# Moving the softmax factors back into the attention loop, unpadded prompt transposes and another order of the weight splits, in a one-core encoder layer

## The chip, the cores and the metric

The kernel runs on one core of one Trainium2 chip. The metric is the time of one execution in microseconds, as the device counts it. The core has TensorE (matrix products, its weight loads listed apart as PEld), VectorE (DVE), ScalarE (ACT), GpSimd (POOL) and SyncE (SP), which issues most of the DMAs. Each engine runs its own stream in order and waits on semaphores.

## The reference

One encoder layer on two sequences: a sample of 1024 tokens and a prompt of 512, width 1024. The kernel treats them as one array of 1536 tokens.

```python
proj = x @ w_in                       # [u | q_lat | kv_lat | k_rope]
pool_out = _pool_mixer(...)           # window means of u, times w_pool, times pool_scale
sc = (q_nope @ k_nope.T + q_rope @ k_rope.T) * scale
p  = jax.nn.softmax(sc, axis=-1)      # 8 heads; keys of the same sequence
o  = p @ v
mix = concatenate([pool_out, attn_out]) @ w_o
x = LN(alpha * x + mix)
aff = softmax(x @ w_router)           # 16 experts
gate, idx = top_k(aff.T, cap)         # 128 sample rows and 64 prompt rows per expert
h  = silu(xe @ w_gate) * (xe @ w_up)
out[idx] += (h @ w_down) * gate
x = LN(alpha * x + out)
```

## The kernel before

All is float32. A large product is made of three (or two) products in the faster fp32r format: each operand is split into hi (rounded, by ScalarE) and lo (the rest, by VectorE subtracting), and hi*hi, hi*lo and lo*hi are added up in PSUM (`three_passes`, L74).

There are four phases, each a block in which the engines run their own programs, with a barrier between blocks: A projects, B is attention, C is the output product with the first layer norm, the router and the top-k, D are the experts with the last layer norm.

**Phase B** (`phase_attention`, L527). A loop over 4 pairs of heads; each pair has 6 blocks (two heads by two sample halves and the prompt) and in them 20 steps. A step computes scores (PE), the row maximum (`maximum`, DVE), the exponential with the row sum (`exponent`, ACT), the transposes of the probabilities (`transpose_probs`, PE), and their hi and lo parts (`round_probsT`, ACT; `rest_probsT`, DVE). Two tiles of 128 queries make a unit, 12 to a pair, 48 in all. For a unit `outputs` (L1020, PE) multiplies with v_hi and v_lo at once into the one bank `ps_o`: partitions 0 to 63 hold the hi part, 64 to 127 the lo part. `copy_low` (L796, ACT) moves the lo part, `divide` (L912, DVE) adds both into `o_out`, and the semaphore `o_added` releases `ps_o` for the next unit and the store by SyncE. The result isn't yet divided by the row sums: the reciprocals (L905) are kept in `inv_sum` and stored once a head to the scratch array `inv`, a float to a row (L697).

**Phase C** (`phase_mix`, L1096). A loop over 12 tiles of 128 tokens. SyncE's `load_mix` loads the pooled part, the attention part and, twice, the stored factors spread over 64 partitions (L1186). VectorE's `scale_attention` (L1311) multiplies, then the split and W_o's product follow. The eight slices of W_o are loaded, rounded and split at the start; tile 0's product follows their splits.

**Phase D** (`phase_experts`, L1641). A loop over 16 experts. GpSimd gathers 128 sample rows and 64 prompt rows by index. `turn_pair` (L1906, PE) transposes them, in four pairs of 128 columns, each behind a quarter of the previous expert's down products; the sample's transposes (L1917) and the prompt's (L1918) alternate, and the prompt's tile has 128 rows, of which the upper 64 are zeroed once (L1724). `gate_up` runs over four slices f of the hidden width: a gate product into `ps_g`, an up product into `ps_u`, one bank each. For a slice ScalarE copies the rest of the gate (g2), rounds h of the slice before (`round_h`), applies Silu, copies the rest of the up product (u2), and rounds one chunk of weights (`split`, L1786); VectorE adds the gate (g), splits h of the slice before, takes the lo part of one chunk (`split`, L1847), adds the up product (u) and multiplies (h). An expert's weights are six chunks of 1 MB: 0 and 2 gate, 1 and 3 up, 4 and 5 down. TensorE may start the next gate product when g is added, the next up product when u is added:

```python
pe.wait_ge(lo_done, N_CHUNKS * e + UP[f // 2] + 1)
pe.wait_ge(u_added, 4 * e + f)
gate_or_up(ps_u, UP[f // 2], f, u_done)
```

Of the kernel before, what the change touches and what calls it, by code (L numbers as in the profile page):

```python
# [18 lines left out]
P = 128  # L19
D = 1024  # L20
# [506 lines left out]
def phase_attention(nc, ident, dram):  # L527

    with ExitStack() as ctx:
# [25 lines left out]
        def o_cols(unit):  # L555

            return slice(unit % 2 * 2 * P, (unit % 2 + 1) * 2 * P)

# [3 lines left out]

        def tile_of(n):

            b, tiles = steps[n]
            return slice(b % 3 * 4 + tiles[0], b % 3 * 4 + tiles[-1] + 1)

        def half_place(n, h):
# [17 lines left out]
        row_sum, inv_sum = m.sb("row_sum", [P, 4]), m.sb("inv_sum", [P, 2, N_TILES])  # L586
# [4 lines left out]
        o_low = m.sb("o_low", [V_DIM, 2 * P])  # L591
# [24 lines left out]
        o_done, inv_done, o_low_copied, o_added = (  # L616
            m.sem("b_" + x) for x in ("o_done", "inv_done", "o_low_copied", "o_added"))
        inv_stored = [m.sem(f"b_inv_stored{h}") for h in range(2)]
# [36 lines left out]
        def _(sp):  # L655
# [24 lines left out]
            def step(i, last=False):  # L680
# [6 lines left out]
                for b in range(BLOCKS):  # L687
# [3 lines left out]
                    sp.wait_ge(o_added, UNITS * i + 2 * b + 2)  # L691
                    sp.dma_start(dram["mixT"][rows, blk * BLK:(blk + 1) * BLK], o_out[:, b % 2, :]).then_inc(o_stored[b % 2], 16)
                    if blk == 2:
                        sp.wait_ge(inv_done, STEPS * i + last_step[2 * b + 1] + 1)
                        of_head = dram["inv"][bass.ds(2 * i + head if last else sp.snap(2 * i + head), 1), :]
                        with nc.allow_non_contiguous_dma("a float per row, once a head"):
                            sp.dma_start(of_head.rearrange("h (t p) -> p (h t)", p=P), inv_sum[:, head, :]).then_inc(inv_stored[head], 16)  # L697
# [4 lines left out]
            for s in range(2):  # L702
                sp.wait_ge(o_stored[s], 16 * 3 * PAIRS)
                sp.wait_ge(inv_stored[s], 16 * PAIRS)
# [146 lines left out]
        def _(dve):  # L851
# [48 lines left out]
            def rest_probsT(i, n):  # L900
                unit, tiles = unit_of[n], slice(steps[n][1][0], steps[n][1][-1] + 1)
                dve.wait_ge(exp_done, STEPS * i + n + 1)
                if n in (0, first_step[3]):
                    dve.wait_ge(inv_stored[n > 0], 16 * i)
                nc.vector.reciprocal(inv_sum[:, steps[n][0] // 3, tile_of(n)], row_sum[:, tiles]).then_inc(inv_done, 1)  # L905
# [70 lines left out]
        def _(pe):  # L976
# [43 lines left out]
            def outputs(i, unit, part=0):  # L1020
# [5 lines left out]
                pe.wait_ge(o_added, UNITS * i + unit)  # L1026
                parts = 2 if unit in SPLIT else 1
                for k in range(part * nk // parts, (part + 1) * nk // parts):
                    both = v_parts[:, start // P + k, head, :, :].rearrange("p a v -> p (a v)")
                    nc.tensor.matmul(ps_o[:, 0:2 * P], both, pT_hi[unit % 2][:, k, :], start=k == 0, stop=False)  # L1030
                    last = nc.tensor.matmul(ps_o[:, 0:2 * P], both, pT_lo[unit % 2][:, k, :], start=False, stop=k == nk - 1)  # L1031
                if part == parts - 1:
                    last.then_inc(o_done, 1)
# [62 lines left out]
def phase_mix(nc, ident, dram, route, experts):  # L1096

    with ExitStack() as ctx:
# [6 lines left out]
        mix_raw, inv_rows = m.sb("mix_raw", [P, 2, 4, P]), m.sb("inv_rows", [P, 2, 4, P])  # L1105
# [28 lines left out]
        inv_loaded, mix_scaled = [m.sem(f"c_inv_loaded{s}") for s in range(2)], m.sem("c_mix_scaled")  # L1134
# [43 lines left out]
        def _(sp):  # L1178
            def load_mix(s, slot):
# [80 lines left out]
        def _(act):  # L1260
            def round_attention(s, slot):
                act.wait_ge(mix_scaled, s + 1)
# [47 lines left out]
        def _(dve):  # L1310
            def scale_attention(s, slot):  # L1311
# [19 lines left out]
            for n, k in enumerate(K_ORDER):  # L1331
                dve.wait_ge(w_hi_done, n + 1)
                if n == 4:
                    scale_attention(1, 1)
# [306 lines left out]
def phase_experts(nc, ident, dram, route, experts):  # L1641

    with ExitStack() as ctx:
# [141 lines left out]
        def _(act):  # L1785
# [277 lines left out]
```

## Time and profile before

| | |
|---|---|
| three runs | 1458.57, 1462.76, 1463.04 us (median 1462.76) |
| profiled execution | 1458.57 us, its span from first to last instruction 1456.6 us |
| mean granted TensorE clock | 0.929 |
| busy share of the span | PE 83%, DVE 67%, ACT 49%, POOL 28% |
| phase A | to about 225 us |
| phase B | to about 655 us |
| phase C | to about 909 us, the last 80 us of it mostly top-k on VectorE |
| phase D | to about 1375 us, then the last layer norm |

The span is the stretch that the profile covers; the execution's own time is 2 us longer. Times in the profile are in us from the start of the span unless marked ns. A busy share is an average over stages that different engines limit, so each stage has to be read by itself: which engine has no gaps in it, and whom it waits for where it has. A duration of TensorE is that of one instruction from its start to its modelled end; its instructions overlap, so what one costs in a stream is the distance between starts.

### The profile page before, as it was taken

Reading aid. Unit: us, or ns where it says so; the run is one execution under the profiler, and the core shown is the slowest. Engines: PE = TensorE matmul, PEld = TensorE weight load, DVE = VectorE, ACT = ScalarE, POOL = GpSimd, SP = SyncE. Lnnn points to the kernel's source line nnn. Section 1 sums busy time; section 2 is a strip of 40 time slices with the busy share of each in tenths; the row PEclk is TensorE's granted clock in tenths of the full one; section 3 lists DMA queues with packets and bytes.
Section 4 is the critical chain, followed back from the end, with each engine's and each line's share of the span. In section 5 each row is a group of like instructions: output and inputs, shape, how many; then the busy total and the mean of one; then the engine's idle time right before and its main releaser. Section 6 shows DMA issues by size and latency. Waiting matters only on the chain. (4 is left out here: it accounts for less than half of the span.)

```text
span 1456.6 us, 22197 instructions
## 1 busy us (share of the span) xinstructions
PE 1205.3 (83%) x7370; PEld 1076.0 (74%) x7370; DVE 976.4 (67%) x1541; ACT 712.1 (49%) x1218; POOL 411.6 (28%) x456
## 2 busy tenths in 40 slices
PE   3999994598898998966999950799999999999910
PEld 3989993477687776855888840799999999999910
DVE  7555525778777787855554599477777777777645
ACT  4222224466666676743222212476667666766523
POOL 2332300564400000000222215134333433343158
PEclk9999997799999999987999975799999999999965
DMA  7333327223400100009544440688888898889355
GB/s 270 110 108 108 109 81 239 98 84 64 83 11 11 39 9 8 11 12 290 180 145 158 162 177 0 225 260 271 273 276 259 266 285 271 258 268 279 100 182 186
DMA packets 160236, 226.79 MB, mean 156 GB/s; under 512 B 25153, under 2 KB 125249, under 8 KB 160193
## 3 DMA queue, kind: packets, MB, share of 16 engines
q1 hardware_dynamic: 150336, 191.64, 40.4%
q0 software_dynamic: 9856, 34.61, 9.7%
q8 instruction: 23, 0.38, 0.1%
q14 instruction: 21, 0.16, 0.0%
HBM read 171.12 MB, written 55.10 MB: 155 GB/s over the span
## 5 line engine op out<-in xcount | busy, mean ns | idle before, releaser
L1849 DVE TENSOR_TENSOR w_lo<-w_raw,w_hi 128x2048 fp32r<-128x2048 f32 x92 | 210.0, 2282 | 0.0
L1796 ACT ACTIVATE w_hi<-w_raw 128x2048 fp32r<-128x2048 f32 x92 | 175.8, 1911 | 0.0
L1929 PE MATMUL ps_gate<-xT_hi_lo,w_hi 128*128 128x384 f32 x448 | 132.3, 359 | 1.4 <-DVE xT_hi_lo L1854 1.4
L1929 PE MATMUL ps_up<-xT_hi_lo,w_hi 128*128 128x384 f32 x448 | 130.6, 355 | 0.0
L1706 POOL TENSOR_TENSOR d_wait_carrier<-d_zero 128x1 f32<-128x1 f32 x78 | 36.4, 467 | 291.0 <-PE ps_xT L1918 150.9
L783 ACT ACTIVATE pT_hi<-ps_probsT 128x512 fp32r<-128x512 f32 x160 | 86.9, 596 | 59.5 <-PE ps_probsT L1016 59.4
L792 ACT ACTIVATE probs<-ps_scores,neg_max 128x1024 f32<-128x1024 f32 (+1 forms) x96 | 93.2, 974 | 43.4 <-DVE neg_max L897 42.6
L1930 PE MATMUL ps_gate<-xT_hi_lo,w_lo 128*128 128x192 f32 x448 | 112.9, 252 | 0.0
L1930 PE MATMUL ps_up<-xT_hi_lo,w_lo 128*128 128x192 f32 x448 | 112.3, 251 | 0.0
L897 DVE TENSOR_REDUCE neg_max<-ps_scores 128x1 f32<-128x1024 f32 (+1 forms) x80 | 97.0, 1213 | 21.2 <-PE ps_scores L78 21.2
L909 DVE TENSOR_TENSOR pT_lo<-ps_probsT,pT_hi 128x512 fp32r<-128x512 f32 x160 | 101.3, 672 | 4.9 <-ACT pT_hi L783 4.9
L1030 PE MATMUL ps_o<-pT_hi,v_hi_lo 128*128 128x256 f32 x320 | 84.9, 298 | 19.8 <-DVE v_hi_lo L929 11.4
L1016 PE MATMUL ps_probsT<-ident,probs 128*128 128x128 f32 x640 | 85.0, 276 | 16.8 <-DVE pT_lo L909 8.8
L1016 PEld LDWEIGHTS ps_probsT<-ident,probs 128*128 128x128 f32 x640 | 72.3, 141 | 35.2 <-DVE pT_lo L909 23.4
L1929 PEld LDWEIGHTS ps_gate<-xT_hi_lo,w_hi 128*128 128x128 f32 x448 | 85.3, 190 | 2.3 <-issue 1.7
L1930 PEld LDWEIGHTS ps_gate<-xT_hi_lo,w_lo 128*128 128x128 f32 x448 | 86.4, 193 | 0.6
L1930 PEld LDWEIGHTS ps_up<-xT_hi_lo,w_lo 128*128 128x128 f32 x448 | 85.4, 191 | 0.0
L1929 PEld LDWEIGHTS ps_up<-xT_hi_lo,w_hi 128*128 128x128 f32 x448 | 84.4, 188 | 0.0
L76 PE MATMUL ps_mix<-w_hi,mix_hi 128*128 128x512 f32 x192 | 79.3, 413 | 5.7 <-DVE w_lo L1335 5.7
L1031 PE MATMUL ps_o<-pT_lo,v_hi_lo 128*128 128x256 f32 x320 | 80.7, 285 | 0.0
L1030 PEld LDWEIGHTS ps_o<-pT_hi,v_hi_lo 128*128 128x128 f32 x320 | 61.4, 192 | 24.2 <-issue 10.0
L76 PE MATMUL ps_scores<-k_hi,q_hi 128*128 128x512 f32 x160 | 66.9, 418 | 11.9 <-DVE q_lo L891 9.7
(256 smaller groups left out, 3505.5 us busy)
## 6 DMA issues: line engine op xcount, KB each, us to landing
w_raw<-in_w_gate SPq DMA_DIRECT2D x32, 1024.0 KB, 8.4
w_raw<-in_w_up SPq DMA_DIRECT2D x32, 1024.0 KB, 10.4
w_raw<-in_w_down SPq DMA_DIRECT2D x32, 1024.0 KB, 6.9
scratch_x<-x SPq DMA_DIRECT2D x24, 512.0 KB, 4.8
x_again<-scratch_x SPq DMA_DIRECT2D x12, 512.0 KB, 3.4
scratch_acc<-acc_out SPq DMA_DIRECT2D x12, 512.0 KB, 3.1
w_raw<-scratch_acc SPq DMA_DIRECT2D x12, 512.0 KB, 3.9
w_in_raw<-in_w_in SPq DMA_DIRECT2D x8, 592.0 KB, 8.7
```

What stands on the lines that cost most here:

```text
L76: nc.tensor.matmul(out, a_hi, b_hi, start=first, stop=False)
L783: act.activation(pT_hi[unit % 2][half_place(n, h)], ps_t[h][:, :].rearrange("p (k t) -> p k t", t=P), ACT.Copy).then_inc(t_hi_done, 1)
L792: last = act.activation(probs[:, n % 2, x * width:(x + 1) * width], ps_s[n % 2][:, x * width:(x + 1) * width], ACT.Exp, bias=neg_max[:, n ...
L897: nc.vector.tensor_reduce(neg_max[:, n % 2, 0:count], ps_s[n % 2][:, :].rearrange("p (x c) -> p x c", x=count), op=ALU.max, axis=AX.X, neg ...
L909: nc.vector.tensor_tensor(pT_lo[unit % 2][at], ps_t[h][:, :].rearrange("p (k t) -> p k t", t=P), f32(pT_hi[unit % 2][at]), ALU.subtract).t ...
L1016: last = nc.tensor.transpose(ps_t[h][:, k * P:(k + 1) * P], probs[:, n % 2, (4 * h + k) * P:(4 * h + k + 1) * P], ident[:, :])
L1030: nc.tensor.matmul(ps_o[:, 0:2 * P], both, pT_hi[unit % 2][:, k, :], start=k == 0, stop=False)
L1031: last = nc.tensor.matmul(ps_o[:, 0:2 * P], both, pT_lo[unit % 2][:, k, :], start=False, stop=k == nk - 1)
L1796: act.activation(w_hi[c][:, :], raw[:, c, :], ACT.Copy).then_inc(hi_done, 1)
L1849: nc.vector.tensor_tensor(w_lo[c][:, :], raw[:, c, :], f32(w_hi[c][:, :]), ALU.subtract).then_inc(lo_done, 1)
L1929: nc.tensor.matmul(ps[:, 0:2 * N], w_hi[chunk][:, at], xT[:, k, :], start=k == 0, stop=False)
L1930: nc.tensor.matmul(ps[:, 0:N], w_lo[chunk][:, at], xT[:, k, 0:N], start=False, stop=False)
```

## The change

In phase B each unit gets two more products: a column of `inv_sum`, spread to 64 columns, times the identity, which puts the factors of 128 queries on 64 partitions into the free half of `ps_o`. `divide` adds the two parts into `o_sum`, waits for that, and multiplies it with the factors from PSUM into `o_out`; the semaphore `o_scaled` takes the place of `o_added`. The scratch array `inv`, its stores, its loads and `scale_attention` are gone. In phase D the prompt's tile has 64 rows and its transposes are 64 rows by 64 columns of the identity; the memset is gone, and the transposed rows lie closer in PSUM. ScalarE rounds a chunk ahead of the Silu instead of behind the copy of the up product. VectorE takes the lo part of the chunk that ScalarE rounds in the same slice (4, 5, then 0, 1 of the next expert, and 2, 3 among the transposed rows), where it took the one before it.

```diff
@@ phase B, SyncE @@
-                    sp.wait_ge(o_added, UNITS * i + 2 * b + 2)
+                    sp.wait_ge(o_scaled, UNITS * i + 2 * b + 2)
...
-                    if blk == 2:
-                        sp.wait_ge(inv_done, STEPS * i + last_step[2 * b + 1] + 1)
-                        of_head = dram["inv"][bass.ds(2 * i + head if last else sp.snap(2 * i + head), 1), :]
...
-                            sp.dma_start(of_head.rearrange("h (t p) -> p (h t)", p=P), inv_sum[:, head, :]).then_inc(inv_stored[head], 16)
@@ phase B, VectorE @@
-                nc.vector.reciprocal(inv_sum[:, steps[n][0] // 3, tile_of(n)], row_sum[:, tiles]).then_inc(inv_done, 1)
+                nc.vector.reciprocal(inv_sum[:, tiles], row_sum[:, tiles]).then_inc(inv_done, 1)
...
                 dve.wait_ge(o_low_copied, UNITS * i + unit + 1)
+                nc.vector.tensor_tensor(o_sum[:, :], ps_o[0:V_DIM, 0:2 * P], o_low[:, :], ALU.add).then_inc(o_added, 1)
                 dve.wait_ge(o_stored[b % 2], 16 * (3 * i + b // 2))
-                nc.vector.tensor_tensor(o_out[:, b % 2, o_cols(unit)], ps_o[0:V_DIM, 0:2 * P], o_low[:, :], ALU.add).then_inc(o_added, 1)
+                dve.wait_ge(o_added, UNITS * i + unit + 1)
+                nc.vector.tensor_tensor(o_out[:, b % 2, (unit % 2) * 2 * P:(unit % 2 + 1) * 2 * P], o_sum[:, :],
+                                        ps_o[0:V_DIM, 2 * P:4 * P], ALU.mult).then_inc(o_scaled, 1)
@@ phase B, TensorE @@
-                pe.wait_ge(o_added, UNITS * i + unit)
+                pe.wait_ge(o_scaled, UNITS * i + unit)
...
+                pe.wait_ge(inv_done, STEPS * i + last_step[unit] + 1)
+                for x in range(2):
+                    at = unit % 2 * 2 + x
+                    last = nc.tensor.matmul(ps_o[0:V_DIM, (2 + x) * P:(3 + x) * P], inv_sum[:, at:at + 1].to_broadcast([P, V_DIM]),
+                                            ident[:, :], start=True, stop=True)
+                last.then_inc(o_done, 1)
@@ phase C @@
-                for half in range(2):
-                    of_heads = dram["inv"].rearrange("(k h) t -> h k t", h=2)[half, :, cols]
-                    sp.dma_start(inv_rows[half * V_DIM:(half + 1) * V_DIM, slot, :, :],
-                                 of_heads.partition_broadcast(V_DIM)).then_inc(inv_loaded[slot], 16)
...
-            def scale_attention(s, slot):
...
-                nc.vector.tensor_tensor(mix_raw[:, slot, :, :], mix_raw[:, slot, :, :], inv_rows[:, slot, :, :], ALU.mult).then_inc(mix_scaled, 1)
@@ phase D, GpSimd @@
-            pool.memset(x_rows_p[:, :], 0.0).then_inc(zeroed, 1)
@@ phase D, ScalarE @@
                         round_h(e, f - 1)
+                    if f < 2:
+                        split(e, 4 + f, reuse=not first)
+                    elif not last:
+                        split(e + 1, f - 2)
                     act.wait_ge(g_added, 4 * e + f + 1)
...
                     act.activation(u2[:, f % 2, :], ps_u[:, N:2 * N], ACT.Copy).then_inc(u2_copied, 1)
-                    if f < 2:
-                        split(e, 4 + f, reuse=not first)
-                    elif not last:
-                        split(e + 1, f - 2)
@@ phase D, VectorE @@
-                    if f == 0 and not first:
-                        split(e, 3)
-                    elif f in (1, 2):
-                        split(e, 3 + f)
-                    elif f == 3 and not last:
-                        split(e + 1, 0)
+                    if f < 2:
+                        split(e, 4 + f)
+                    elif not last:
+                        split(e + 1, f - 2)
...
-                    split(e + 1, 1)
+                    split(e + 1, 2)
                     rest_x(e + 1, 2)
                     rest_x(e + 1, 3)
-                    split(e + 1, 2)
+                    split(e + 1, 3)
@@ phase D, TensorE @@
-                    nc.tensor.transpose(ps_turn[pair][:, k, 0:P], x_rows[:, src], ident[:, :])
-                    last = nc.tensor.transpose(ps_turn[pair][:, k, P:2 * P], x_rows_p[:, src], ident[:, :])
+                    nc.tensor.transpose(ps_turn[pair][:, k * N:k * N + CS], x_rows[:, src], ident[:, :])
+                    last = nc.tensor.transpose(ps_turn[pair][:, k * N + CS:(k + 1) * N], x_rows_p[:, src], ident[0:CP, 0:CP])
```

## Rows read from the trace of the kernel before

**Rows 1.** Busy time by stage; columns: stretch, length, PE, PEld, DVE, ACT, POOL, clock, DMA, GB/s.
```profile
285.00:644.00 359.00, 322.75 (x1964) 275.21 (x1964) 279.67 (x465) 237.06 (x459) 56.45 (x48) 0.99 0.17 38
...
657.00:685.00 28.00, 17.66 (x68) 14.45 (x69) 14.32 (x16) 10.41 (x12) 0.34 (x3) 0.69 1.03 325
...
920.00:1375.00 455.00, 453.64 (x2860) 425.02 (x2861) 336.65 (x481) 306.31 (x436) 161.67 (x227) 0.99 0.83 259
```

**Rows 2.** TensorE's waits in the attention loop: total, times, longest.
```profile
PE ps_o L1030 <- DVE o_out L917: 8.4, 7, 3.3
```

**Rows 3.** TensorE's timeline in a mix step: start, duration, instruction.
```profile
717.40 0.39 PE L78 MATMUL ps_mix<-w_hi,mix_lo 128*128 128x512 f32 x1
717.72 1.92 PE L1484 MATMUL ps_router<-x1T,w_router 128*16 128x128 f32 x16
719.57 1.16 PE L1455 MATMUL ps_x1T<-d,w_pool 128*128 128x128 f32 x8
```

**Rows 4.** TensorE's timeline around one pair of expert transposes, and next expert.
```profile
1001.40 0.39 PE L76 MATMUL ps_y_sample<-w_hi,hT_hi_lo 128*128 128x512 f32 x1
...
1002.54 0.39 PE L78 MATMUL ps_y_sample<-w_hi,hT_hi_lo 128*128 128x512 f32 x1
...
1003.44 0.40 PE L77 MATMUL ps_y_sample<-w_lo,hT_hi_lo 128*128 128x512 f32 x1
...
1030.54 0.39 PE L76 MATMUL ps_y_sample<-w_hi,hT_hi_lo 128*128 128x512 f32 x1
```

**Rows 5.** The present pass of VectorE from ps_o: min/median/max ns.
```profile
L917 DVE TENSOR_TENSOR o_out<-ps_o,o_low x48: 406/417/419, 294.2 to 643.6; 64x256 f32<-64x256 f32 x48
```

**Rows 6.** SyncE's waits at the end of the attention phase.
```profile
SPq L704 <- DMA scratch_inv<-inv_sum: 9.1, 1, 9.1
```

**Rows 7.** Single rows: the issue of two loads, and a memset.
```profile
663.93 4.12 SPq L1186 DMA_DIRECT2D inv_rows<-scratch_inv  x2
...
909.51 0.96 POOL L1724 MEMSET x_rows_prompt<- 128x1024 f32 x1
```

**Rows 8.** Weight loads of two transposes: count, min/median/max ns.
```profile
L1496 PEld LDWEIGHTS ps_affinity<-ident,logitsT x12: 133/133/176, 709.5 to 871.4; 16*128 16x128 f32 x12
...
L1918 PEld LDWEIGHTS ps_xT<-ident,x_rows_prompt x128: 138/138/230, 917.6 to 1358.2; 128*128 128x128 f32 x128
```

**Rows 9.** TensorE's timeline around a 16-row transpose.
```profile
724.46 0.39 PE L78 MATMUL ps_mix<-w_hi,mix_lo 128*128 128x512 f32 x1
724.78 0.23 PE L1496 MATMUL ps_affinity<-ident,logitsT 16*128 16x16 f32 x1
724.94 0.50 PE L76 MATMUL ps_mix<-w_hi,mix_hi 128*128 128x512 f32 x1
725.28 0.40 PE L77 MATMUL ps_mix<-w_lo,mix_hi 128*128 128x512 f32 x1
```

**Rows 10.** ScalarE's timeline in slice 1 of an expert.
```profile
1019.38 0.33 ACT L1813 ACTIVATE gate_rest<-ps_gate 128x192 f32<-128x192 f32 x1
1019.60 0.36 ACT L1805 ACTIVATE hT_hi_lo<-h 128x192 fp32r<-128x192 f32 x1
...
1021.88 1.91 ACT L1796 ACTIVATE w_hi<-w_raw 128x2048 fp32r<-128x2048 f32 x1
```

**Rows 11.** VectorE's timeline in the same slice.
```profile
1019.74 0.36 DVE L1871 TENSOR_TENSOR gate<-ps_gate,gate_rest 128x192 f32<-128x192 f32 x1 [1.26 <-ACT gate_rest L1813]
...
1020.35 2.28 DVE L1849 TENSOR_TENSOR w_lo<-w_raw,w_hi 128x2048 fp32r<-128x2048 f32 x1
1022.55 0.35 DVE L1881 TENSOR_TENSOR up<-ps_up,up_rest 128x192 f32<-128x192 f32 x1
1023.00 0.36 DVE L1884 TENSOR_TENSOR h<-silu_gate,up 128x192 f32<-128x192 f32 x1
```

**Rows 12.** TensorE's first up product of slices 1 and 2.
```profile
1019.18 0.33 PE L1929 MATMUL ps_up<-xT_hi_lo,w_hi 128*128 128x384 f32 x1
...
1023.72 0.33 PE L1929 MATMUL ps_up<-xT_hi_lo,w_hi 128*128 128x384 f32 x1
```

More of the change, by code:

```diff
@@ L615, in phase_attention @@
         t_done, t_hi_done, t_lo_done = m.sem("b_t_done"), m.sem("b_t_hi_done"), m.sem("b_t_lo_done")
-        o_done, inv_done, o_low_copied, o_added = (
-            m.sem("b_" + x) for x in ("o_done", "inv_done", "o_low_copied", "o_added"))
-        inv_stored = [m.sem(f"b_inv_stored{h}") for h in range(2)]
+        o_done, inv_done, o_low_copied, o_added, o_scaled = (
+            m.sem("b_" + x) for x in ("o_done", "inv_done", "o_low_copied", "o_added", "o_scaled"))
         o_stored = [m.sem(f"b_o_stored{s}") for s in range(2)]
@@ L1030, in outputs @@
                     nc.tensor.matmul(ps_o[:, 0:2 * P], both, pT_hi[unit % 2][:, k, :], start=k == 0, stop=False)
-                    last = nc.tensor.matmul(ps_o[:, 0:2 * P], both, pT_lo[unit % 2][:, k, :], start=False, stop=k == nk - 1)
-                if part == parts - 1:
-                    last.then_inc(o_done, 1)
+                    nc.tensor.matmul(ps_o[:, 0:2 * P], both, pT_lo[unit % 2][:, k, :], start=False, stop=k == nk - 1)
+                if part < parts - 1:
+                    return
+                pe.wait_ge(inv_done, STEPS * i + last_step[unit] + 1)
[4 more added lines that the diff above has]
+                last.then_inc(o_done, 1)
             pe.wait_ge(lat_lo_done, splits_before[2 * KVT_])
@@ L1104, in phase_mix @@
         d = m.sb("d", [P, 2, 4, P])
[L1105 removed]
+        mix_raw = m.sb("mix_raw", [P, 2, 4, P])
         mix_hi, mix_lo = m.sb("mix_hi", [P, 2, KD, P], F32R), m.sb("mix_lo", [P, 2, KD, P], F32R)
@@ L1261, in round_attention @@
             def round_attention(s, slot):
-                act.wait_ge(mix_scaled, s + 1)
+                act.wait_ge(mix_loaded[slot], 16 * ((s - slot) // 2 + 1) if isinstance(s, int) else 8 * (s - slot) + 16)
                 if not isinstance(s, int) or s >= 2:
@@ L1418, in step @@
                     nc.vector.tensor_copy(to, ps_a[rows_of(s - 2), P:2 * P]).then_inc(aff_copied, 1)
-                if not isinstance(s, int) or s + 2 < N_TILES:
-                    scale_attention(s + 2, slot)
                 early_topk(s, 1)
@@ L1667, in phase_experts @@
         ps_ys, ps_yp = m.ps("ps_y_sample", (P, D)), m.ps("ps_y_prompt", (P, D))
-        ps_turn = [ps_x[pair % 2][:, :].rearrange("p (k t) -> p k t", t=2 * P) for pair in range(4)]
+        ps_turn = [ps_x[pair % 2][:, :] for pair in range(4)]
         hi_done, lo_done = experts.hi_done, experts.lo_done
@@ L1722, in _ @@
             pool.memset(zero[:, :], 0.0).then_inc(zeroed, 1)
-            pool.memset(x_rows_p[:, :], 0.0).then_inc(zeroed, 1)
             copy_index(0)
-            pool.wait_ge(zeroed, 2)
+            pool.wait_ge(zeroed, 1)
             pool.wait_ge(index_copied, 2)
             gather(0, x_rows)
-            gather(1, x_rows_p[0:CP, :])
+            gather(1, x_rows_p)
             norm.fill(pool)
@@ L1743, in gather_rows @@
                 gather(0, x_rows)
-                gather(1, x_rows_p[0:CP, :])
+                gather(1, x_rows_p)
             def copy_lists(e, carriers):
@@ L1800, in round_x @@
                 act.activation(xT[:, 2 * pair:2 * pair + 2, 0:N],
-                               ps_turn[pair][:, :, 0:N], ACT.Copy).then_inc(x_hi_done, 1)
+                               ps_turn[pair][:, 0:2 * N].rearrange("p (k t) -> p k t", t=N), ACT.Copy).then_inc(x_hi_done, 1)
             def round_h(e, f):
@@ L1866, in _, with step @@
                 rest_x(0, pair)
-            def step(e, first=False, last=False):
+            def step(e, last=False):
                 for f in range(FT):
@@ L1896, in step @@
                                                op0=ALU.mult, op1=ALU.add).then_inc(yp_scaled, 1)
-            step(0, first=True)
-            with dve.Fori(1, N_EXPERTS - 1) as e:
+            with dve.Fori(0, N_EXPERTS - 1) as e:
                 step(e)
@@ L1910, in turn_pair @@
                         pe.wait_ge(gathered[q], 16 * e + 16)
-                    if isinstance(e, int) and e == 0:
-                        pe.wait_ge(zeroed, 2)
                 elif pair > 1:
```

25 lines of the change are left out of this document (5 added, 20 removed).

## The prediction, made before the change was run

> **What bounds the kernel now.** I read the busy time by stage first, then TensorE's waits in the attention phase, then single instructions where the change touches them. The stage table [rows 1] shows three different places. In the attention loop (285 to 644 us) TensorE is busy 322.75 of 359 us, VectorE 279.67, ScalarE 237.06: TensorE sets the pace, with some 36 us of gaps in it. In seven of the gaps, 8.4 us, the next unit's output product waits for the last one to leave ps_o [rows 2]. At the start of the mix phase (657 to 685) TensorE has 17.66 of 28 us and a granted clock of 0.69, and the DMA engines are full. In the expert phase (920 to 1375) TensorE is busy 453.64 of 455 us. So what lengthens TensorE's stream in the expert phase lengthens the kernel, one for one, and what lengthens it in attention nearly so.
>
> **The change has five parts. Part 1, attention: 1/sum goes back into the loop.** For each of the 48 units TensorE gets two float32 products of 128 columns with a 64-column stationary operand. A float32 product that is no transpose is two instructions: the router's eight products of a tile stand as x16 in [rows 3]. An instruction of 128 columns costs 0.11 us: four transposes fit between 1002.54 and 1003.44, less 0.46 for the two 512-column products beside them [rows 4]. The sixteen router instructions take 719.57 - 717.40 - 0.23 = 1.94 us, and sixteen times 0.11 is 1.76, so 0.18 us goes to entering and leaving that narrow shape. Coming back into a 512-column product it may be 0.25, as in part 4. A unit then costs 4 x 0.11 + 0.18 to 0.25, I take 0.65, and 48 x 0.65 = 31 us. VectorE gets a second pass of the shape of the first, 0.417 us [rows 5], with a wait on itself in between, say 0.5 us: 24 us in all. It runs beside TensorE, but ps_o is now released by this second pass, so the seven waits of 8.4 us grow by about half a microsecond each, 3.5 us. Queued behind it on VectorE are the rope addition and the row maximum of the next step, for which ScalarE's exponential waits. Against that, TensorE's other gaps can swallow a few microseconds. I let these cancel and keep 31 us. The low bound is 31 less the 36 us of gaps, but not all gaps come where the work comes and VectorE's own 24 us must also go somewhere, so 15; the high bound is both engines' additions one behind the other, 55.
>
> **Part 2, what that removes.** At the end of attention SyncE waits 9.1 us for the last store of the factors, one float to a row, after the wait for the last output's [rows 6]. Nothing else runs there, and TensorE's next work is in the next phase: -9 us, low 8, high 9.1. The six such stores inside the loop lie beside other work.
>
> **Part 3, the mix phase without the factors.** Twelve scaling passes of VectorE and 24 broadcast loads go. After 685 us TensorE never waits for them. At the start they matter: the issue of two of them held SyncE 4.12 us, with half of W_o's loads behind it [rows 7], in a stage with 10 us of TensorE's idle time [rows 1]. The first slice of W_o gains least from that, the later ones most: 1 if the first sets the pace, 5 if the last does and the other issues count too. I take -3 us.
>
> **Part 4, the prompt rows' transposes in the experts.** 128 of them, eight an expert, go from 128 rows by 128 columns to 64 rows by 64. Two things could happen. The streamed part halves, but it is not what takes the time: the weight load does. A load of 16 rows by 128 columns takes 133 ns, one of 128 by 128 takes 138 [rows 8], so fewer rows give nothing: 0 us. And the shape on the rows changes. The one place of this trace where an instruction with few rows stands among full ones is the 16-row transpose of the logits [rows 9]: from the product before it (724.46) to the second after it (725.28) is 0.82 us, of which 0.46 is the two products' own time and 0.11 a transpose. 0.25 us is left, for going in and out of the shape: its load does not start ahead, under the product before it, nor does the next product's under it. The prompt transposes alternate with the full-size sample ones, so each pays it: 8 x 16 x 0.25 = 32 us. The padding to 128 rows had cost nothing beside that, one 0.96 us memset [rows 7]. Bounds: 0, if 64 rows are not treated as 16 are, and 128 x 0.36 = 46.
> The Trainium skill, in TensorEngine Tiling (Array Packing), Key Properties, says that "Changing tiling mode (not just tile) drains the TensorE"; [rows 9] agree, with 0.25 us. By the rule the 64-row transposes pay as I have it, without it the sum would be 32 us lower. The Trainium skill, in TensorE: Matmul & The Clock Gate, LDWEIGHTS, has the load's time go with the columns and not the rows; [rows 8] agree.
> The first gather no longer waits for that memset: -1 us.
>
> **Part 5, the order of the weight splits.** ScalarE's rounding pass w_hi (1.91 us) moves from behind the copy of the up product to before the Silu, and VectorE's w_lo pass (2.28 us) takes the chunk just rounded and no longer the one before. So VectorE's pass now begins when ScalarE's ends. Count from T, when ScalarE takes the gate product of slice f (1019.38 in [rows 10]). Rounding h of the slice before starts at T + 0.22 and takes 0.36; ScalarE starts its next 0.11 before the end of the last (1019.38 + 0.33, next at 1019.60), so w_hi starts at T + 0.47 and ends at T + 2.38. VectorE follows 0.03 after (1019.71, 1019.74), w_lo from T + 2.41, and the addition of the up product follows 2.20 later, as now [rows 11], takes 0.35 and ends at T + 4.96. TensorE wants its bank for the next up product at T + 4.34 (1023.72 in [rows 12]). At present that addition ends at 1022.90 (1022.55 + 0.35), 0.8 us early. Behind it is a loop that is longer than TensorE's period: h -> rounding (0.03 + 0.25) -> w_hi 1.91 -> w_lo 0.03 + 2.20 -> up addition to the start of h 0.45 -> h 0.36, together 5.23 us, where TensorE's slice takes 4.54 (1019.18 to 1023.72). So slice 0, which has no h to round, costs 0.37, slices 1 and 2 cost 5.23 - 4.54 = 0.69 each; behind slice 3 come the down products, for which the lag is no matter (6 us of them stand before h of slice 3 is needed). 1.75 an expert, 1.06 in the last, which has no splits in its slices 2 and 3: 15 x 1.75 + 1.06 = 27 us, and 28 with a hand-over of 0.03 each. Bounds: 15 if w_hi starts earlier than I have it, 36. What the order gives, weight buffers free about a slice earlier, is worth nothing: TensorE has only 1.4 us to gain in the whole phase [rows 1].
>
> **Sum.** 31 - 9 - 3 + 32 - 1 + 28 = +78 us on the profiled execution's 1458.6 us (span 1456.6 and 2 around it): 1536.6. The three runs' median is 1462.8, 4 higher, within what runs of this kernel differ by (0.3%, which is also the bound for no change below); I put the forecast between, 1538.
>
> **Rivals.**
> - *64 rows are free.* If only very narrow shapes drain the array, part 4 is 0: 1538 - 32 = 1506. For it: 16 rows are an eighth of the array and 64 are half of it, and the trace has nothing between. Against: the only few-row instruction in a full stream paid. 0.2.
> - *The order is covered.* If ScalarE reaches w_hi so early that the up addition is in time, part 5 is a few us: 1538 - 25 = 1513. Against: the two passes alone are 4.1 us of a 4.54 us slice, and the rest of the loop is 1.1. 0.1.
> - *Attention adds twice.* If the step is bound by the chain scores, maximum, exponential, transpose, split rather than by TensorE, VectorE's 24 us come on top: 1562. For it: TensorE already waits for VectorE [rows 2]. Against: VectorE has 79 us of its own to spare there [rows 1]. 0.1.
> - *Faster.* The queue in front of the mix phase is where it could come from: without the small broadcast packets the loads of W_o, which fill the DMA engines there, land together, and TensorE starts at full clock. At most the stage of 28 us shrinks by its idle 10 us, with 9 from part 2: 19 us. It decides only if parts 1, 4 and 5 cost under that between them; with all three at nothing it gives 1462.8 - 19 = 1444. 0.02, and 0.01 that gains and costs cancel.
>
> **How the numbers follow.** All three costs as worked out: 0.57, 1538, its own range 1520 to 1555. The range of 8 in 10 takes in the first two rivals nearly and part of the third: 1503 to 1566. Faster by over 0.3% 0.02, within 0.3% 0.01, slower 0.97.
>
> **What would show it.** In the new profile: TensorE idle ahead of the up product, released by the up addition, about 45 times with 0.7 us (part 5); the expert's period, from one expert's first down product to the next one's, 32.9 us where it is 29.14 (1001.40 to 1030.54 in [rows 4]); the distance over a pair of transposes, from the product before to the second behind, 1.4 us where it is 0.90 (part 4); the attention loop 31 us longer with its new product at about 0.65 us a unit (part 1); 9 us less between the last output and the mix phase. I am wrong if the expert's period is under 31.5 us, or if the loop grows by under 15 or over 50.

## The result, and the profile after

| | before | after |
|---|---|---|
| median of the runs | 1461.43 us (4 runs, 1458.57 to 1463.04) | 1542.35 us (4 runs, 1537.97 to 1543.59) |
| profiled execution | 1458.57 us | 1543.24 us |
| mean granted TensorE clock | 0.929 | 0.936 |

The changed kernel is slower: the ratio is 1.055, 95% interval 1.052 to 1.058. The forecast was 1538 us, range 1503 to 1566.

Both profiled executions were cut at the same milestones. Times are in us; each length is the distance between two starts in one trace.

| stretch | before | after | difference | forecast |
|---|---|---|---|---|
| to the first product into `ps_o` | 285.3 | 285.9 | +0.6 | 0 |
| attention loop, to the start of its last `o_out` | 358.3 | 387.1 | +28.8 | +31 |
| to the first instruction of the mix phase | 12.4 | 3.2 | -9.2 | -9 |
| mix phase, to the last pass of the routing | 253.0 | 250.5 | -2.5 | -3 |
| to the first expert transpose | 8.6 | 7.5 | -1.1 | -1 |
| experts, to the start of the last `y_prompt_rows` | 473.1 | 541.2 | +68.1 | +60 |
| last layer norm | 65.9 | 66.0 | +0.1 | 0 |

Together +84.8 us, which is the whole difference of the two spans.

The stages of the new kernel, with the columns of [rows 1]:

```profile
285.90:673.00 387.10, 357.74 (x2156) 299.64 (x2156) 299.82 (x512) 237.05 (x459) 57.38 (x48) 0.98 0.12 35
676.00:705.00 29.00, 19.89 (x78) 16.44 (x79) 15.61 (x18) 11.16 (x13) 1.37 (x6) 0.71 0.93 316
935.00:1475.00 540.00, 515.63 (x2942) 445.17 (x2942) 349.98 (x491) 307.17 (x445) 120.08 (x229) 0.99 0.73 221
```

In attention TensorE is busy 35 us longer than before and its gaps have shrunk from 36 to 29 us. In the expert phase it had 1.4 us of gaps and now has 24. The clock there is still 0.99, so it is work and waits that have grown.

TensorE's waits, expert phase first, then the attention loop (us in total, times, longest):

```profile
PE ps_up L1899 <- DVE up L1854: 22.2, 47, 0.5
```

```profile
PE ps_o L1015 <- DVE v_hi_lo L914: 11.1, 4, 4.8
PE ps_o L1015 <- DVE o_out L901: 8.2, 8, 2.7
PE ps_probsT L1001 <- DVE pT_lo L891: 6.9, 6, 1.8
```

The wait on the up addition is new and comes 47 times: three slices in each of 15 experts and two in the last. The wait for `ps_o` is what it was [rows 2], 8.2 us against 8.4.

A pair of transposes in TensorE's timeline of the new kernel (start, duration, instruction), against [rows 4]:

```profile
1000.58 0.39 PE L78 MATMUL ps_y_sample<-w_hi,hT_hi_lo 128*128 128x512 f32 x1
1000.80 0.27 PE L1887 MATMUL ps_xT<-ident,x_rows_sample 128*128 128x128 f32 x1
1001.01 0.27 PE L1888 MATMUL ps_xT<-ident,x_rows_prompt 64*128 64x64 f32 x1
1001.21 0.33 PE L1887 MATMUL ps_xT<-ident,x_rows_sample 128*128 128x128 f32 x1
1001.47 0.27 PE L1888 MATMUL ps_xT<-ident,x_rows_prompt 64*128 64x64 f32 x1
1001.67 0.51 PE L76 MATMUL ps_y_sample<-w_hi,hT_hi_lo 128*128 128x512 f32 x1
1002.01 0.40 PE L77 MATMUL ps_y_sample<-w_lo,hT_hi_lo 128*128 128x512 f32 x1
```

From the product before to the second one behind it is 1.43 us, where it was 0.90. The instructions are hardly longer than they were; their starts stand 0.20 to 0.26 us apart instead of 0.11. The reader sees it in the distances, not in the durations.

VectorE's and TensorE's side of the up addition in the new kernel, from one slice to the next, against [rows 11] and [rows 12]:

```profile
1025.46 2.29 DVE L1824 TENSOR_TENSOR w_lo<-w_raw,w_hi 128x2048 fp32r<-128x2048 f32 x1 [1.38 <-ACT w_hi L1771]
1027.67 0.35 DVE L1854 TENSOR_TENSOR up<-ps_up,up_rest 128x192 f32<-128x192 f32 x1
1028.17 0.41 PE L1899 MATMUL ps_up<-xT_hi_lo,w_hi 128*128 128x384 f32 x1 [0.46 <-DVE up L1854]
...
1030.73 2.29 DVE L1824 TENSOR_TENSOR w_lo<-w_raw,w_hi 128x2048 fp32r<-128x2048 f32 x1 [1.38 <-ACT w_hi L1771]
1032.93 0.35 DVE L1854 TENSOR_TENSOR up<-ps_up,up_rest 128x192 f32<-128x192 f32 x1
```

The up additions are 5.26 us apart, where TensorE's slice took 4.54. The stall is therefore 0.72 us, although the wait stands in the table as 0.46. An idle time counts from the modelled end of the last instruction, and in a stream without a stall the next one starts 0.16 before that end (in the kernel before, 1023.53 + 0.36 and 1023.72). The first product behind the stall also takes 0.25 to the next start (1028.17 to 1028.42), where it is 0.17 without a stall. Together that is 0.70.

The experts' period, from one expert's first down product to the next one's:

```profile
1030.53 0.39 PE L76 MATMUL ps_y_sample<-w_hi,hT_hi_lo 128*128 128x512 f32 x1
...
1064.01 0.39 PE L76 MATMUL ps_y_sample<-w_hi,hT_hi_lo 128*128 128x512 f32 x1
```

It is 33.48 us, against 29.14 before and 32.9 in the forecast.

### The profile page after: what moved, and what is told of

It is laid out like the page before. It is cut to its first block and busy times, and to the rows that moved or that the text cites. A ratio compares the mean times of both kernels' runs of the same rounds, so it can differ in the third digit from the quotient of the medians.

```text
span 1541.4 us, 22547 instructions
## 1 busy us (share of the span) xinstructions
PE 1286.3 (83%) x7562; PEld 1106.7 (72%) x7562; DVE 996.6 (65%) x1577; ACT 708.5 (46%) x1218; POOL 363.3 (24%) x455
## 5 line engine op out<-in xcount | busy, mean ns | idle before, releaser
L1899 PE MATMUL ps_up<-xT_hi_lo,w_hi 128*128 128x384 f32 x448 | 134.3, 364 | 22.2 <-DVE up L1854 22.2
L1683 POOL TENSOR_TENSOR d_wait_carrier<-d_zero 128x1 f32<-128x1 f32 x78 | 32.4, 415 | 402.7 <-PE ps_xT L1888 227.6
L1015 PEld LDWEIGHTS ps_o<-pT_hi,v_hi_lo 128*128 128x128 f32 x320 | 62.1, 194 | 24.0 <-issue 12.2
L76 PE MATMUL ps_scores<-k_hi,q_hi 128*128 128x512 f32 x160 | 70.6, 441 | 8.8 <-DVE q_lo L875 7.3
```

Of the source, the lines that this page charges most:

```text
L76: nc.tensor.matmul(out, a_hi, b_hi, start=first, stop=False)
L1899: nc.tensor.matmul(ps[:, 0:2 * N], w_hi[chunk][:, at], xT[:, k, :], start=k == 0, stop=False)
```

## The experiments

Every ratio is against the kernel before, on the same chip in the same hour. Loop lengths are cut at the milestones of the table above.

**The three parts alone.** `att_only` has the changes of the attention and mix phases (parts 1 to 3), `turn_only` those of the transposes (part 4), and `order_only` those of the split order (part 5), all as in the diff of the change.

> The kernel before with the attention part alone (parts 1 to 3 of the prediction). Theory: the parts add up, so the attention loop grows by about 29 us, the end of attention and the start of the mix phase give back 9 and 2.5: +17 us, about 1478, and the expert phase stays as it is. Rival: attention's added work and the expert phase's hide one another in the changed kernel (for example through the DMA queues), so alone it comes out another way: 1465 or 1500, with an expert period other than 29.1 us.

> The kernel before with the 64-row prompt transposes alone. Theory (change of shape on the rows): the distance over a pair of transposes is 1.43 us where it was 0.90, 64 times, +34 us, less 1 for the memset: about 1494. Rival (64 rows are free, and what the changed kernel shows around them comes from the late weight splits): within 3 us of the kernel before.

> The kernel before with the order of the weight splits alone, transposes padded as before. Theory (loop h, rounding, w_hi, w_lo, up addition, h of about 5.26 us against TensorE's 4.54): slices 0 to 2 of an expert wait 0.6 to 0.7 us each, about 33 us in all, 1494, and the expert period is 31.2 us. Rival (only the idle time that the profile books ahead of the up product is lost, 22 us in the changed kernel, the rest of the expert phase's growth belonging to the transposes): 1483.

| | median us | ratio, 95% | attention loop | expert phase |
|---|---|---|---|---|
| att_only | 1475.46 | 1.008 (1.006 to 1.010) | 381.0 | 471.2 |
| turn_only | 1494.65 | 1.021 (1.020 to 1.023) | 359.3 | 508.0 |
| order_only | 1495.37 | 1.022 (1.020 to 1.024) | 358.5 | 507.0 |

Transposes alone add 34.9 us to the expert phase, the order alone 33.9; together that is 68.8, and the whole change has 68.1. The parts simply add up. The order alone shows the wait of the full change, so it doesn't need the slower transposes:

```profile
PE ps_up L1926 <- DVE up L1879: 22.3, 47, 0.5
```

**Is it the shape, or the changing of it?** `turn_grouped` is turn_only with the two sample transposes of a pair first and the two prompt transposes behind them: the same instructions, half the changes of shape.

```diff
                 for k in range(2):
                     src = slice((2 * pair + k) * P, (2 * pair + k + 1) * P)
                     nc.tensor.transpose(ps_turn[pair][:, k * N:k * N + CS], x_rows[:, src], ident[:, :])
+                for k in range(2):
+                    src = slice((2 * pair + k) * P, (2 * pair + k + 1) * P)
                     last = nc.tensor.transpose(ps_turn[pair][:, k * N + CS:(k + 1) * N], x_rows_p[:, src], ident[0:CP, 0:CP])
```

> As turn_only, but of a pair's four transposes the two of the sample come first and then the two of the prompt, so that the shape changes into 64 rows and out of it once a pair and not twice. Theory (the change costs, not the instruction): half of turn_only's added time goes, the distance over a pair falls from 1.43 to about 1.17 us, about 1477. Rival (every 64-row instruction is itself dearer by 0.13 us and more, or its output's place is): no difference from turn_only, 1494.

Measured: 1478.95 us, ratio 1.010 (1.008 to 1.011), expert phase 487.5 us, so +14.4 where the alternating order has +34.9. TensorE's timeline, with x2 standing for two instructions in a row:

```profile
1010.50 0.40 PE L78 MATMUL ps_y_sample<-w_hi,hT_hi_lo 128*128 128x512 f32 x1
1010.74 0.38 PE L1913 MATMUL ps_xT<-ident,x_rows_sample 128*128 128x128 f32 x2
1011.05 0.34 PE L1916 MATMUL ps_xT<-ident,x_rows_prompt 64*128 64x64 f32 x2
1011.32 0.50 PE L76 MATMUL ps_y_sample<-w_hi,hT_hi_lo 128*128 128x512 f32 x1
1011.65 0.40 PE L77 MATMUL ps_y_sample<-w_lo,hT_hi_lo 128*128 128x512 f32 x1
```

Product to product is now 1.15 us. No change of shape gives 0.90, one visit to the narrow shape 1.15, two visits 1.43: the visits cost 0.25 and 0.28 us. This settles the price of part 4. The Trainium skill, in TensorEngine Tiling (Array Packing), Key Properties, has the drain come with a change of mode; these three distances agree.

**Where does the order cost?** The edit moves ScalarE's pass and it changes which chunk VectorE takes. Each was made alone: `act_early` moves only ScalarE's pass ahead of Silu, `same_chunk_late` changes only VectorE's chunk.

```diff
@@ act_early, ScalarE @@
+                    if f < 2:
+                        split(e, 4 + f, reuse=not first)
+                    elif not last:
+                        split(e + 1, f - 2)
                     act.wait_ge(g_added, 4 * e + f + 1)
...
                     act.activation(u2[:, f % 2, :], ps_u[:, N:2 * N], ACT.Copy).then_inc(u2_copied, 1)
-                    if f < 2:
-                        split(e, 4 + f, reuse=not first)
-                    elif not last:
-                        split(e + 1, f - 2)
@@ same_chunk_late, VectorE @@
-                    if f == 0 and not first:
-                        split(e, 3)
-                    elif f in (1, 2):
-                        split(e, 3 + f)
-                    elif f == 3 and not last:
-                        split(e + 1, 0)
+                    if f < 2:
+                        split(e, 4 + f)
+                    elif not last:
+                        split(e + 1, f - 2)
...
-                    split(e + 1, 1)
+                    split(e + 1, 2)
                     rest_x(e + 1, 2)
                     rest_x(e + 1, 3)
-                    split(e + 1, 2)
+                    split(e + 1, 3)
```

> The kernel before with half of part 5: ScalarE rounds a weight chunk ahead of the Silu, VectorE still takes the lo part of the chunk rounded a slice earlier. Nothing is left out. Theory (the cost of the order is the chain ScalarE's rounding, then VectorE's lo part, within one slice; without the same-chunk coupling there is none): VectorE's pass starts where it does now, the up additions come in time, the expert phase stays at 473 us, ratio 0.998 to 1.003. Rival (the place of the 1.9 us pass on ScalarE ahead of Silu is itself what delays h and the up addition): expert phase 20 to 34 us longer, ratio 1.014 to 1.023, waits of TensorE on h or on the up addition.

> The kernel before with the other half of part 5: VectorE takes the chunk that ScalarE rounds in the same slice, but ScalarE rounds it where it did before, behind the copy of the up product. Nothing is left out. Theory (the coupling within a slice costs, and by how late ScalarE's pass ends): ScalarE's pass now ends about 4.4 us after it took the gate product, VectorE's lo part then takes 2.2 and the up addition ends at about T + 7 against the T + 4.3 at which TensorE wants its bank, 2.8 us in three slices of four: expert phase 110 to 140 us longer, ratio 1.075 to 1.095. ScalarE's early place in the change then is what keeps part 5 at 34 us. Rival (the coupling costs its 34 us wherever ScalarE's pass stands): ratio 1.02 to 1.025.

`act_early`: 1464.12 us, ratio 1.001 (0.999 to 1.003), an expert's period 29.14 us as before. The early place of the 1.9 us pass costs nothing. What costs is that VectorE waits for ScalarE within a slice.

`same_chunk_late`: 1672.07 us, ratio 1.146 (1.140 to 1.152), expert phase 685.7 us, +212.6 where 110 to 140 was expected. The direction held and the size didn't. TensorE waits 47 times for the up addition, most often 2.63 us. Two stalled slices' up products, by stage and in TensorE's timeline:

```profile
1104.40:1106.80 2.40, 2.39 (x17) 2.40 (x18) 1.02 (x4) 0.63 (x2) 0.00 (x0) 1.00 1.05 212
...
1018.00:1022.60 4.60, 4.59 (x17) 4.60 (x18) 1.02 (x4) 0.63 (x2) 1.10 (x8) 0.50 1.01 295
```

```profile
1104.41 0.41 PE L1926 MATMUL ps_up<-xT_hi_lo,w_hi 128*128 128x384 f32 x1 [2.63 <-DVE up L1879]
...
1106.76 0.34 PE L1926 MATMUL ps_gate<-xT_hi_lo,w_hi 128*128 128x384 f32 x1
```

```profile
1018.01 0.66 PE L1926 MATMUL ps_up<-xT_hi_lo,w_hi 128*128 128x384 f32 x1 [2.63 <-DVE up L1879]
...
1022.41 0.52 PE L1926 MATMUL ps_gate<-xT_hi_lo,w_hi 128*128 128x384 f32 x1
```

The idle time ahead of both is the same. Behind the first the granted clock is 1.00 and the up product takes 2.35 us (1104.41 to 1106.76). Behind the second the clock is 0.50, 1.2 GHz instead of 2.4, and the same product takes 4.40 us (1018.01 to 1022.41). ScalarE's late pass waits for the end of that product, so the product stands inside the loop: restart 0.5 us, product, copy with its hand-overs 0.5, `w_hi` 1.9, `w_lo` 2.2. At the full clock that is 7.4 us from one up addition to the next (1103.91 and 1111.34). It is 2.9 above the 4.54 of a slice, which is what my expectation had, and 47 times 2.9 is 135 us. At the lower clock it is 9.5 us (1017.51 and 1027.03).

The 46 such distances have a mean of 8.5 us, so the lower clock adds about 50 us there. TensorE also waits 19.0 us, in 16 times, for the splits of the transposed rows, where the kernel before has 0.3. Some 10 of the 212.6 us are left unexplained. So the expectation had left out the clock, and the later splits of the transposed rows. Why the same idle time brings the lower clock in one slice and not in another is not shown.

**What do the factors cost in attention?** Four kernels without the division: `no_factors` leaves out every factor, `att_products` adds to it only TensorE's two products, `att_pass` only VectorE's second pass, and `att_pass_free` is att_pass with ps_o released behind the first pass, the second taking both inputs from SBUF.

```diff
@@ att_pass against no_factors: a second pass, ps_o released behind it @@
-                nc.vector.tensor_tensor(o_out[...], ps_o[0:V_DIM, 0:2 * P], o_low[:, :], ALU.add).then_inc(o_scaled, 1)
+                nc.vector.tensor_tensor(o_sum[:, :], ps_o[0:V_DIM, 0:2 * P], o_low[:, :], ALU.add).then_inc(o_added, 1)
+                dve.wait_ge(o_added, UNITS * i + unit + 1)
+                nc.vector.tensor_tensor(o_out[...], o_sum[:, :], ps_o[0:V_DIM, 0:2 * P], ALU.mult).then_inc(o_scaled, 1)
@@ att_pass_free against att_pass @@
+                dve.wait_ge(o_scaled, UNITS * i + unit)
...
-                                        ps_o[0:V_DIM, 0:2 * P], ALU.mult).then_inc(o_scaled, 1)
+                                        o_sum[:, :], ALU.mult).then_inc(o_scaled, 1)
...
-                pe.wait_ge(o_scaled, UNITS * i + unit)
+                pe.wait_ge(o_added, UNITS * i + unit)
```

`att_wide` is att_only with the factor products 128 columns wide instead of 64, so that they have the shape of their neighbours:

```diff
-                    last = nc.tensor.matmul(ps_o[0:V_DIM, (2 + x) * P:(3 + x) * P], inv_sum[:, at:at + 1].to_broadcast([P, V_DIM]),
+                    last = nc.tensor.matmul(ps_o[:, (2 + x) * P:(3 + x) * P], inv_sum[:, at:at + 1].to_broadcast([P, P]),
```

> Leaves the division by the row sums out altogether: no products, no second pass, no stored factors, no scaling in the mix phase. It gives parts 2 and 3 of the prediction by themselves and the base for the next three kernels. Theory (the last store is waited for by all, 9.2 us, and the first loads of the mix phase stand in the queue, 2.5): about 1453 against 1465 us of the kernel before. Rival (the end of attention is bound by something else, and only the 2.5 us go): 1462.

> no_factors and the two products a unit on TensorE, whose result nobody reads (the output stays undivided). Theory (TensorE sets the pace of the attention loop): nearly all of the added time is here, 48 x 0.6 less what its gaps take, 18 to 26 us, about 1475, the same as att_only within 5. Rival (the chain through VectorE sets the pace): 8 us or less, 1461.

> no_factors and the second pass of VectorE with its wait for the first, without the products on TensorE (it multiplies by the undivided output itself, so that the values are others). Theory: VectorE has 79 us to spare in the loop, so only the later release of ps_o counts, 8 waits by half a microsecond: +4 us, 1457. Rival (chain through VectorE): 48 x 0.5 = 24 us, 1477.

> att_only with the factors' products 128 stationary columns wide (on all 128 partitions of the bank, of which the same 64 are read), so TensorE stays in its full shape. Theory (entering and leaving the 64-column shape costs about 0.2 us a unit): 48 x 0.2 = 9 us less than att_only, about 1466, and the distance from the last product with the values to the first of the factors falls from 0.20 to 0.11 us. Rival (it is the products themselves): 1475, as att_only.

> The attention loop without any division by the row sums (left out, as in no_factors) but with VectorE's second pass a unit as in att_pass, with two differences: it multiplies the sum by itself out of SBUF, so it doesn't read ps_o, and ps_o is released to TensorE after the first pass. It is to tell how VectorE's pass costs 21 us where no_factors has none. Theory A (VectorE's time: the pass delays the row maximum and the splits queued behind it): the loop stays at about 383 us, ratio 1.003 against the kernel before. Theory B (the bank: TensorE's next output product waits half a microsecond longer for ps_o): the loop falls back to 359 to 363 us, ratio 0.989 to 0.992.

| | median us | ratio, 95% | loop | TensorE's gaps in it | clock in it | loop less clock |
|---|---|---|---|---|---|---|
| no_factors | 1447.03 | 0.989 (0.987 to 0.991) | 359.1 | 36 | 0.985 | 353.8 |
| att_products | 1467.89 | 1.003 (1.001 to 1.006) | 383.1 | 24 | 0.976 | 374.0 |
| att_pass | 1469.08 | 1.003 (1.001 to 1.005) | 383.0 | 52 | 0.971 | 372.0 |
| att_pass_free | 1476.51 | 1.009 (1.006 to 1.013) | 386.9 | 51 | 0.954 | 369.2 |
| att_wide | 1471.28 | 1.005 (1.003 to 1.007) | 379.2 | 34 | 0.982 | 372.3 |
| att_only | 1475.46 | 1.008 (1.006 to 1.010) | 381.0 | 28 | 0.996 | 379.3 |

Without any division the kernel is 16 us faster than the one before, where 12 was expected, so the factors weren't free there either: 9.2 of it is the late store and 2.5 the mix phase, the rest isn't explained. Of the two additions each alone costs 21 us (1.003 against 0.989, of 1461), and both together 28, each of these good to some 4 us. My expectation for att_pass, that VectorE's pass would hide and cost 4, failed; its rival had 24.

And `att_pass_free` shows that it isn't the bank. For `ps_o` held by the output additions TensorE waits 6.1 us in no_factors and 13.3 in att_pass, and with the earlier release 5.7 again, and yet the loop doesn't come back. It is even 4 us longer, for which there is no experiment. TensorE waits more for the splits that stand behind the pass in VectorE's queue (total, times, longest, in att_pass_free):

```profile
PE ps_probsT L1002 <- DVE pT_lo L891: 15.3, 18, 3.7
...
PE ps_o L1016 <- DVE o_sum L899: 5.7, 7, 1.0
```

In no_factors the first of these is 9.8 us, in 8 times. In att_pass TensorE's gaps are 15 us more than in no_factors, and the same 1964 instructions keep it busy 8 us longer, 331.1 against 322.7.

The last two columns are about the clock. It can account for at most (0.985 - 0.971) x 383 = 5 of the 8 us by which att_pass keeps TensorE busy longer. In these loops TensorE falls to 1.2 GHz for a while after gaps in its work. Two stretches of `att_pass_free`:

```profile
320.00:325.00 5.00, 1.98 (x11) 1.64 (x10) 4.89 (x7) 2.26 (x6) 4.84 (x3) 0.80 0.00 0
325.00:330.00 5.00, 5.00 (x17) 4.14 (x16) 3.68 (x5) 1.89 (x3) 4.84 (x3) 0.52 0.14 30
```

TensorE has 1.98 us of work in the first five, and is at 0.52 and never idle in the second. A loop of length L at mean clock c loses at most (1 - c) x L by it: 0.046 x 386.9 = 18 us here, 2 in att_only. The last column takes off all of that, so it is an estimate, and a low one. By it the products alone cost 20, the pass alone 18 (15 with the bank free early), both 26. So a longer VectorE chain works twice: it delays TensorE, and now and then a gap brings the lower clock. Two things limit these numbers. The runs of the attention kernels spread over 12 to 19 us, those of the kernel before over some 12. And the loops of att_only and att_wide are those of executions 9 and 6 us under their medians, so loops and ratios needn't agree closely.

The price of one unit's products can be read at TensorE: last product of the unit, the two new ones, then the next scores. First the narrow form, from the changed kernel, then att_wide:

```profile
416.55 0.28 PE L1016 MATMUL ps_o<-pT_lo,v_hi_lo 128*128 128x256 f32 x1
416.75 0.65 PE L1023 MATMUL ps_o<-ident,inv_sum 128*64 128x128 f32 x4
417.33 0.50 PE L76 MATMUL ps_scores<-k_hi,q_hi 128*128 128x512 f32 x1
417.67 0.39 PE L77 MATMUL ps_scores<-k_lo,q_hi 128*128 128x512 f32 x1
```

```profile
291.42 0.28 PE L1016 MATMUL ps_o<-pT_lo,v_hi_lo 128*128 128x256 f32 x1
291.53 0.61 PE L1023 MATMUL ps_o<-ident,inv_sum 128*128 128x128 f32 x4
291.90 0.48 PE L76 MATMUL ps_scores<-k_hi,q_hi 128*128 128x512 f32 x1
292.21 0.40 PE L77 MATMUL ps_scores<-k_lo,q_hi 128*128 128x512 f32 x1
```

From first to last it is 1.12 us in the narrow form and 0.79 in the wide one; without products, in the kernel before, it is 0.35 (both medians over the loop). So a unit costs 0.77 us, of which 0.44 is four instructions of 0.11 and 0.33 the narrow shape. Twice the columns are cheaper. Of the 48 x 0.33 = 16 us that the wide form saves in the stream, 4 reach the kernel by the ratios, whose intervals overlap, and 7 by the last column; 9 was expected. TensorE's gaps are 6 us longer in the wide form's loop.

**Can the late store be mended in the kernel before?** `early_store` stores a head's factors in two parts, the second ahead of the wait for the last output.

```diff
-                    sp.wait_ge(o_added, UNITS * i + 2 * b + 2)
-                    sp.dma_start(dram["mixT"][rows, blk * BLK:(blk + 1) * BLK], o_out[:, b % 2, :]).then_inc(o_stored[b % 2], 16)
-                    if blk == 2:
+                    if blk > 0:
+                        part = slice(0, 8) if blk == 1 else slice(8, 12)
                         sp.wait_ge(inv_done, STEPS * i + last_step[2 * b + 1] + 1)
...
-                            sp.dma_start(of_head.rearrange("h (t p) -> p (h t)", p=P), inv_sum[:, head, :]).then_inc(inv_stored[head], 16)
+                            sp.dma_start(of_head[:, part.start * P:part.stop * P].rearrange("h (t p) -> p (h t)", p=P),
+                                         inv_sum[:, head, part]).then_inc(inv_stored[head], 16)
+                    sp.wait_ge(o_added, UNITS * i + 2 * b + 2)
+                    sp.dma_start(dram["mixT"][rows, blk * BLK:(blk + 1) * BLK], o_out[:, b % 2, :]).then_inc(o_stored[b % 2], 16)
```

> The kernel before, with one edit: the scratch store of the factors, 1536 floats a head, goes in two parts, 1024 of them behind block 1 and 512 behind block 2 ahead of the wait for the last output tiles. Nothing is left out. Theory (part 2 of the prediction: the last store is late because it is issued after the last output, and it lasts by its count of floats): at the end of attention SyncE's wait for it shrinks from 9.1 us to about 1, the gap from the last output pass to the mix phase from 12.4 us to about 4.5, and the kernel takes 8 us less, ratio 0.9945. Rival (the wait comes from the many small descriptors in the queues, wherever they are issued): the wait stays over 6 us, ratio 0.998 to 1.000.

1461.69 us, ratio 0.999 (0.997 to 1.001): no difference that the runs can show. In the profiled execution the gap shrank from 12.4 to 8.0 us, not to 4.5; 4.4 us would be a ratio of 0.997, at the edge of the interval. SyncE's waits at the end of its attention phase, then in the changed kernel:

```profile
SPq L705 <- DMA scratch_mixT<-o_out: 6.6, 1, 6.6
```

```profile
SPq L688 <- DMA scratch_mixT<-o_out: 1.8, 1, 1.8
```

The wait has moved from the factors to the large store behind them, which lands late, where without the factors it takes 1.8 us. And a part of the floats doesn't land in that part of the time: 512 or 1024 of them take 8.5 to 12.2 us against 10.1 to 10.9 for the 1536 of a whole head. The rival was right.

## Why the prediction was right, and where it was off

The kernel is slower by what was forecast to within 7 us of the profiled execution, 1543.2 against 1536.6, or 4 of the medians. Step by step:

- *The bounds by stage held.* In the expert phase every added microsecond of TensorE came out at the end: 34.9 and 33.9 alone, 68.1 together.
- *Part 4, +32: the mechanism held, the size nearly.* A pair's distance came to 1.43 us, forecast 1.4; 64 x 0.53 = 34 us, measured 34.9. The rival that 64 rows are free fell, and turn_grouped shows that it is the changes that cost. The weight load of 64 rows takes 136 ns, beside 133 for 16 and 138 for 128 [rows 8]. That the load's time goes with the columns, which the prediction also has, doesn't show here: the load of the factor products, 128 rows by 64 columns, takes 136 ns as well.
- *Part 5, +28: the mechanism held, the term was too small by 6.* Slices 1 and 2 cost 0.72 us each and not 0.69, as the loop is 5.26 us and not 5.23. Slice 0 costs 0.65 and not 0.37: its up products start at 1045.93 and 1051.13, 5.20 apart where it was 4.55. There two hand-overs were mis-sized. ScalarE starts `w_hi` 0.35 behind the gate copy (1046.13, 1046.48), forecast 0.22, and from the end of the up addition to TensorE's restart it is 0.15 us (1027.67 + 0.35 to 1028.17), forecast 0.03. So an expert has 2.1 against 1.75, and order_only's period is 2.2 longer. The forecast wait of "about 45 times with 0.7" stands in the trace as 47 times with 0.47, for the reason given at the result.
- *Part 1, +31: the size held, 28.8, and the reasoning only in half.* Three steps of it were off. A unit costs TensorE 0.77 us and not 0.65, so 37 us. The gaps swallow 7 to 8 of that (36 before, 29 now) and not nothing. And "it runs beside TensorE" is not true of VectorE's pass by itself: alone it costs 21 us. It is hidden only where TensorE's own products have already made the loop longer, 28 for both and not 42. Undersized products and neglected gaps cancelled, so that this term came out right is luck. The rival of both one behind the other, 55, is not what happens.
- *The seven waits for* `ps_o` were forecast to grow by 3.5 us. They didn't, 8.2 against 8.4. VectorE's pass alone does lengthen them, from 6.1 to 13.3 us, but att_pass_free shows that releasing the bank earlier doesn't shorten the loop.
- *Parts 2 and 3 and the gather, -9, -3, -1:* -9.2, -2.5, -1.1. The start of the mix phase has the clock at 0.71, as before, so no part of the rival "faster" came.

What stays open: how much of the loop's length in attention is the clock. It rests on an estimate from a mean, and no kernel here holds the clock fixed. The account of one pass that costs 21 us alone and 7 beside the products rests on these ratios and on TensorE's gaps; which wait ends last in each step was not followed. Nor was it tried to hide the transposes' change of shape under a stall.

## What to carry to other kernels

Where TensorE has no gaps, count changes of shape and not the size of the work: padding a tile to its neighbours' shape is cheaper than a smaller tile, and if small ones must be, put them together. A pass of one engine that takes its input from another engine's pass in the same step makes the two durations add up in that step's loop; let it lag by one step, and compare the whole loop with the period of the bounding engine. When two engines of a coupled loop each get more work, measure each addition alone before calling one of them hidden.

## What the runs showed of the hardware

- A visit to a shape with 64 rows, or with 64 columns of the stationary operand, costs a stream of full-size products 0.25 to 0.28 us and 0.33 us.
- Idle stretches of 0.46 us left the granted clock at 0.99 in the expert phase. After idle stretches of 2.63 us it was 1.00 in some slices and down to 0.50 in others, and the same product took 2.35 us or 4.40.
- 1536 single floats take 10.1 to 10.9 us to land, 512 or 1024 of them 8.5 to 12.2, and a large store issued 3.9 us behind them took 6.6 us of waiting where alone it took 1.8.
